# A decoder layer on eight cores: the final norm's sum of squares moved into the FFN-out epilogue, the output transposes pipelined, small loads moved to another queue

### What is the reference?

```python
mod = (silu(c) @ w_ada + b_ada)                  # six modulation vectors per request
h = rms(x, g_mix) * (1 + sc_m) + sh_m
proj = h @ w_in                                   # conv branch, spatial-gating branch, two gates
...
x = x + gt_m * (merged @ w_out)
h2 = rms(x, g_ffn) * (1 + sc_f) + sh_f
gate, up = split(h2 @ w_ffn_in)
x = x + gt_f * ((silu(gate) * up) @ w_ffn_out)
y = x * rsqrt(mean(x * x) + EPS) * g_final        # the final RMSNorm, per token
```

### What was edited?

The third FFN-out pass squares each finished block of `x1`, adds it to a running sum, and multiplies the block by the final gain, which is now held per partition. In the last stage one small matmul sums over the partitions, Ln and Exp make the reciprocal root, and nine small transposes turn it into a column per chunk. The transposes of chunk c+1 are placed ahead of chunk c's scaling, and the scaling is shared by ScalarE and VectorE. The loads of `w_conv`, `hmask` and four columns of `w_sg` move from ScalarE's queue, at the start, to SyncE's queue, behind the nine loads of x and the load of `w_sg`. The load of the gain spread over all partitions goes; a load of 8 KB at the start takes its place.

```diff
+            S.dma("sp", gnat[32:48, :], I["g_final"].rearrange("o (k p) -> (o k) p", p=128), "p_g3")
...
             S.act(cst, cst, AF.Silu)
-            wc = I["w_conv"]
-            for kk in range(3):
-                S.dma("act", C["wconvT"][:, :, kk], bass.AP(wc.tensor, kk * CD, [[1, 128], [128, 8]]), "p_wc", slow=True)
-            S.dma("act", C["hmaskB"][:], bass.AP(I["hmask"].tensor, 0, [[0, 128], [1, 1]]), "p_hm")
-            wsg = I["w_sg"]
-            W4T = C["W4T"]
-            for t4 in range(4):
-                S.dma("act", W4T[:, :, t4], bass.AP(wsg.tensor, t4 * 128, [[1, 4], [128 * 128, 8]]), "p_w4", slow=True)
...
             S.dma("sp", wsg_nat, I["w_sg"].rearrange("g t s -> t g s"), "p_wsg")
+            wc = I["w_conv"]
+            for kk in range(3):
+                S.dma("sp", C["wconvT"][:, :, kk], bass.AP(wc.tensor, kk * CD, [[1, 128], [128, 8]]), "p_wc", slow=True)
+            S.dma("sp", C["hmaskB"][:], bass.AP(I["hmask"].tensor, 0, [[0, 128], [1, 1]]), "p_hm")
+            wsg = I["w_sg"]
+            W4T = C["W4T"]
+            for t4 in range(4):
+                S.dma("sp", W4T[:, :, t4], bass.AP(wsg.tensor, t4 * 128, [[1, 4], [128 * 128, 8]]), "p_w4", slow=True)
...
                         S.tt(x1[:, m, TP:T], x1[:, m, TP:T], tmp64[:], ALU.add)
+                        if j1 == NFF:
+                            if m == 0:
+                                S.act(acc2, x1[:, m, :], AF.Square)
+                            else:
+                                S.act(sqf2, x1[:, m, :], AF.Square)
+                                S.tt(acc2 if m < KC - 1 else accb2, acc2, sqf2, ALU.add)
+                            S.act(x1[:, m, :], x1[:, m, :], AF.Identity, scale=C["gT"][:, 32 + m:33 + m])
...
+            yst = [V(R2, 16384 + i * 8192, F32, [D]) for i in range(2)]
+            def final_T(c):
+                rows = 128 if c < 8 else TS
+                banks = [0, 1, 2, 3] if c % 2 == 0 else [4, 5, 7, 6]
+                S.transposes([(PS[0:rows, banks[m // 4], (m % 4) * 128:(m % 4 + 1) * 128], x1[:, m, c * 128:c * 128 + rows])
+                              for m in range(KC)], ident, tag="yT%d" % c)
+
+            final_T(0)
+            fset = (4, 5, 7)
+            S.mms([(PS[0:2, fset[t], 0:TT[t][1]], onesbf[:, 0:2], accb2[:, TT[t][0]:TT[t][0] + TT[t][1]], True, True)
+                   for t in range(3)], tag="rmsF")
...
+                S.act(PS[0:2, fset[t], 0:n], PS[0:2, fset[t], 0:n], AF.Ln, bias=EPS, scale=1.0 / D)
...
+                S.act(rs2[:, o0:o0 + n], PS[0:2, fset[t], 0:n], AF.Exp, scale=-0.5)
+            S.transposes([(PS[0:(128 if c < 8 else TS), 6, 2 * c:2 * c + 2], rs2[:, c * 128:c * 128 + (128 if c < 8 else TS)])
+                          for c in range(9)], ident, tag="rcol")
+            S.copy("dve", rcol[:, 0:16], PS[:, 6, 0:16])
+            S.copy("dve", rcol[0:TS, 16:18], PS[0:TS, 6, 16:18])
             for c in range(9):
                 rows = 128 if c < 8 else TS
-                b0 = 4 * (c % 2)
-                S.transposes([(PS[0:rows, b0 + m // 4, (m % 4) * 128:(m % 4 + 1) * 128], x1[:, m, c * 128:c * 128 + rows])
-                              for m in range(KC)], ident, tag="yT%d" % c)
-                fq = C["fq"]
-                for q in range(4):
-                    S.act(fjunk[0:rows, q * 512:(q + 1) * 512], PS[0:rows, b0 + q, :], AF.Square, accum_out=fq[0:rows, q:q + 1])
...
-                S.act(fsd[0:rows, c:c + 1], fss[0:rows, c:c + 1], AF.Sqrt, bias=EPS, scale=1.0 / D)
-                S.recip(frs[0:rows, c:c + 1], fsd[0:rows, c:c + 1])
+                banks = [0, 1, 2, 3] if c % 2 == 0 else [4, 5, 7, 6]
+                if c + 1 < 9:
+                    final_T(c + 1)
                 y = yst[c % 2][0:rows]
                 for q in range(4):
-                    S.stt(y[:, q * 512:(q + 1) * 512], PS[0:rows, b0 + q, :], frs[0:rows, c:c + 1],
-                          gfinB[0:rows, q * 512:(q + 1) * 512], ALU.mult, ALU.mult)
+                    if q % 2 == 0:
+                        S.act(y[:, q * 512:(q + 1) * 512], PS[0:rows, banks[q], :], AF.Identity, scale=rcol[0:rows, 2 * c:2 * c + 1])
+                    else:
+                        S.ts(y[:, q * 512:(q + 1) * 512], PS[0:rows, banks[q], :], rcol[0:rows, 2 * c:2 * c + 1], None, ALU.mult)
```

More of the change, by code:

```diff
@@ L337, in build_nc @@
             ones1=sb("ones1", [1, 128]), onesbf=sb("onesbf", [128, 128], BF16),
-            gT=sb("gT", [128, 32]), gnat=sb("gnat", [32, 128]), wconvT=sb("wconvT", [128, 8, 3]),
+            gT=sb("gT", [128, 48]), gnat=sb("gnat", [48, 128]), rcol=sb("rcol", [128, 18]), wconvT=sb("wconvT", [128, 8, 3]),
             hmaskB=sb("hmaskB", [128, 1]), bT=sb("bT", [128, 96]), bnat=sb("bnat", [96, 128]),
@@ L396, in construct @@
             S.act(cst, cst, AF.Silu)
-            wc = I["w_conv"]
-            for kk in range(3):
-                S.dma("act", C["wconvT"][:, :, kk], bass.AP(wc.tensor, kk * CD, [[1, 128], [128, 8]]), "p_wc", slow=True)
-            S.dma("act", C["hmaskB"][:], bass.AP(I["hmask"].tensor, 0, [[0, 128], [1, 1]]), "p_hm")
-            wsg = I["w_sg"]
-            W4T = C["W4T"]
-            for t4 in range(4):
-                S.dma("act", W4T[:, :, t4], bass.AP(wsg.tensor, t4 * 128, [[1, 4], [128 * 128, 8]]), "p_w4", slow=True)
             S.transposes([(PS[:, 6, k * NR:(k + 1) * NR], cst[:, k * 128:(k + 1) * 128]) for k in range(KC)], ident)
             S.copy("dve", C["csilT"][:], PS[:, 6, 0:KC * NR].rearrange("p (k r) -> p k r", r=NR))
-            S.transposes([(PS[:, 7, 0:96], C["bnat"][:]), (PS[:, 7, 96:128], C["gnat"][:])], ident)
+            S.transposes([(PS[:, 7, 0:96], C["bnat"][:]), (PS[:, 7, 96:144], C["gnat"][:])], ident)
             S.copy("dve", C["bT"][:], PS[:, 7, 0:96])
-            S.copy("dve", C["gT"][:], PS[:, 7, 96:128])
+            S.copy("dve", C["gT"][:], PS[:, 7, 96:144])
             ada_state = [0]
@@ L787, in construct @@
             actb = V(R2, 34816, BF16, [16, T])
+            sqf2 = V(R2, 0, F32, [T])
+            acc2 = V(R2, 4352, F32, [T])
+            accb2 = V(R2, 8704, BF16, [T])
+            rs2 = V(R2, 10880, F32, [T])[0:2]
             sg = V(MISC, 0, F32, [2, T])
@@ L824, in construct @@
                 return
[L825 to L829, removed]
+            yst = [V(R2, 16384 + i * 8192, F32, [D]) for i in range(2)]
+            rcol = C["rcol"]
+            def final_T(c):
[3 more added lines that the diff above has]
+                              for m in range(KC)], ident, tag="yT%d" % c)
@@ new lines, in construct @@
+            final_T(0)
+            fset = (4, 5, 7)
+            S.mms([(PS[0:2, fset[t], 0:TT[t][1]], onesbf[:, 0:2], accb2[:, TT[t][0]:TT[t][0] + TT[t][1]], True, True)
+                   for t in range(3)], tag="rmsF")
+            for t in range(3):
+                o0, n = TT[t]
+                S.act(PS[0:2, fset[t], 0:n], PS[0:2, fset[t], 0:n], AF.Ln, bias=EPS, scale=1.0 / D)
+            for t in range(3):
+                o0, n = TT[t]
+                S.act(rs2[:, o0:o0 + n], PS[0:2, fset[t], 0:n], AF.Exp, scale=-0.5)
@@ L835, in construct @@
-                fq = C["fq"]
-                for q in range(4):
-                    S.act(fjunk[0:rows, q * 512:(q + 1) * 512], PS[0:rows, b0 + q, :], AF.Square, accum_out=fq[0:rows, q:q + 1])
-                S.add("dve", lambda e, c=c, rows=rows, fq=fq: e.tensor_reduce(out=fss[0:rows, c:c + 1], in_=fq[0:rows, 0:4],
-                                                                              axis=mybir.AxisListType.X, op=ALU.add),
-                      [fq[0:rows, 0:4]], [fss[0:rows, c:c + 1]])
```

### What did one profiled run look like?

The page is one execution under the profiler, slowest core; times in us unless marked ns, Lnnn a source line. Parts: engine busy times, 40 slices in busy tenths (PEclk is TensorE's granted clock), DMA queues, the critical chain, the costliest instruction groups (busy, mean ns, idle before and its releaser), DMA issues.

```text
span 2295.8 us, 31855 instructions; the slowest of 8 cores (2262.3 to 2295.8 us)
## 1 busy us (share of the span) xinstructions
PE 2040.6 (89%) x13079; PEld 1315.0 (57%) x13079; DVE 450.1 (20%) x980; ACT 288.2 (13%) x619; POOL 200.1 (9%) x193
## 2 busy tenths in 40 slices
PE   0444899999989999999993999999999999999994
PEld 0333566786656555656662666566666656666563
DVE  0113232202001111111335000022100012100135
ACT  0213101140011001111225000000000000000004
POOL 1100010100001111110000000000000000000000
PEclk9765899997889999999997999999999999999998
DMA  8899389993557988996671555455455555554523
GB/s 116 135 162 124 47 103 114 109 111 59 65 65 99 137 93 110 123 136 96 122 124 19 74 74 68 62 74 74 56 74 74 74 74 71 71 66 65 80 36 156
DMA packets 368681, 206.24 MB, mean 90 GB/s; under 512 B 7303, under 2 KB 365831, under 8 KB 366218
## 3 DMA queue, kind: packets, MB, share of 16 engines
q0 software_dynamic: 342784, 174.07, 61.5%
q1 hardware_dynamic: 22349, 30.12, 4.0%
q10 hardware_dynamic: 3408, 0.01, 0.1%
HBM read 368.42 MB, written 9.84 MB: 165 GB/s over the span
## 4 chain that ended last, share of the span: by engine, by line
PE 83%; DMA 11%; DVE 2%; issue 2%; ACT 1%; POOL 0%; DVEq 0%; ACTq 0%; POOLq 0%; SPq 0%
PE PS L216 81%; DMA ring<-w_ada 5%; DMA ring<-w_in 4%; PE PS L230 2%; DVE R L186 1%; DMA wconvT<-w_conv 1%; ACT R L183 1%; DMA R<-cvec 1%; DVE R L190 0%; DVE R L197 0%; POOL ring L238 0%; DMA W4T<-w_sg 0%; DVE R L196 0%; ACT L183 0%; POOL R L387 0%
## 5 line engine op out<-in xcount | busy, mean ns | idle before, releaser
L216 PE MATMUL PS<-R,ring 128*128 128x363 bf16 (+2 forms) x10944 | 1735.4, 320 | 62.9 <-DVE R L186 41.2
L216 PEld LDWEIGHTS PS<-R,ring 128*128 128x128 bf16 x10944 | 1068.5, 98 | 716.7 <-issue 83.1
L186 DVE TENSOR_TENSOR R<-PS,R 128x363 f32<-128x363 f32 (+5 forms) x224 | 102.4, 514 | 405.7 <-PE PS L216 393.2
L186 DVE TENSOR_TENSOR R<-PS,MISC 128x363 bf16<-128x363 f32 x132 | 62.4, 529 | 596.9 <-PE PS L216 596.9
L230 PE MATMUL PS<-ident,R 128*128 128x128 f32 (+5 forms) x456 | 76.4, 329 | 107.9 <-DVE R L196 61.5
L190 DVE SCALAR_TENSOR_TENSOR R<-PS,modT,R 128x363 f32<-128x363 f32 (+1 forms) x192 | 98.2, 567 | 314.6 <-PE PS L216 314.6
L183 ACT ACTIVATE MISC<-PS 128x363 f32<-128x363 f32 x132 | 52.9, 474 | 834.2 <-PE PS L216 834.2
L183 ACT ACTIVATE R<-PS 128x363 f32<-128x363 f32 (+5 forms) x192 | 82.9, 480 | 539.1 <-PE PS L216 425.0
L216 PE MATMUL PS<-ring,csilT 128*18 128x256 bf16 x768 | 102.7, 298 | 40.5 <-DMA ring<-w_ada 40.5
L230 PEld LDWEIGHTS PS<-ident,R 128*128 128x128 f32 (+5 forms) x456 | 66.9, 176 | 117.9 <-issue 115.7
L216 PEld LDWEIGHTS PS<-ring,csilT 128*18 128x18 bf16 x768 | 73.7, 99 | 67.2 <-issue 46.9
(11 more groups left out here) (73 smaller groups left out, 343.6 us busy)
## 6 DMA issues: line engine op xcount, KB each, us to landing
ring<-w_ada POOLq DMA_DIRECT2D x48, 1024.0 KB, 20.8
ring<-w_ffn_in POOLq DMA_DIRECT2D x44, 1024.0 KB, 9.0
ring<-w_in POOLq DMA_DIRECT2D x36, 1024.0 KB, 12.0
ring<-w_ffn_out POOLq DMA_DIRECT2D x16, 1024.0 KB, 9.9
R<-xp SPq DMA_DIRECT2D x8, 1024.0 KB, 15.8
R<-xp SPq DMA_DIRECT2D x16, 512.0 KB, 5.9
ring<-w_out POOLq DMA_DIRECT2D x8, 1024.0 KB, 11.9
yp<-R SPq DMA_DIRECT2D x8, 1024.0 KB, 3.8
```

Of the source, the lines that this page charges most:

```text
L186: return self.add("dve", lambda e: e.tensor_tensor(out=out, in0=in0, in1=in1, op=op), [in0, in1], [out], tag=tag)
L216: ins = e.matmul(o, lhsT=l, rhs=r, start=s0, stop=s1)
```

### What were the times without the change?

| what | value |
| --- | --- |
| time, median of two runs | 2362.54 us (2313.52 and 2411.56) |
| profiled execution | 2297.34 us, its span 2295.8 us |
| TensorE matmul busy | 2040.6 us (89%) |
| VectorE, ScalarE busy | 450.1 us (20%), 288.2 us (13%) |
| DMA engines busy, 40 to 50, 50 to 60, 60 to 70 us | 0.54, 0.09, 0.31 |
| squares of one chunk in the last stage | four, 0.60 us each; ScalarE takes 0.57 from one to the next |
| scaling of one chunk in the last stage | four on VectorE, 2.73 us in all |
| a square over 128x1088, and the add after it (norm before the FFN) | 1.25 us, 1.30 us |
| Ln and Exp over three tiles there, table load to the first use | 1217.28 to 1221.20 us |

### What was predicted before the run?

TensorE's matmuls set the time between the two ends and stay unchanged; gains of 10 us at the start and 10 in the last stage, together 20 from about 2300, give 2280 us, range 2255 to 2335.

### What happened to the run time?

The kernel now needs 0.89% less time.

The changed kernel takes 2280.17 us (median of 38 runs) against 2298.8 us of the kernel before (median of 37 runs). The ratio is 0.9911, with a 95% interval of 0.9893 to 0.9930, so the change saves about 20 us, 0.9%. Every ratio here leaves out the runs in which a die was slowed, so it differs a little from that of the medians.

What follows compares the result with a forecast made beforehand.

Steps and rivals of the forecast that it cites:

- 10 us at the start: Opening stage: net gain of 10 us once ScalarE's first square no longer waits behind its own queue of small transfers.
- 10 in the last stage: Last stage, nine chunks to the end: 42 us instead of 52, a gain of 10.
- a chain some 15 us earlier: Opening: without the small issues on ScalarE's queue, the chain from the first square starts some 15 us earlier.
- the loss: Opening: small loads queue on SyncE behind x and `w_sg`, delaying a product before the main matmuls; net gain 10 us.
- The first store: Last stage: 16 us to the first store, including some 7 us for sum, Ln, Exp and small transposes before scaling.
- the period of a chunk: Last stage: 3.8 us stores with two buffers bound the period near (1.4 + 3.8) / 2 = 2.6 us; eight of 2.7.
- The binding wait: Last stage: a store of 3.8 us with two buffers bounds the chunk period near 2.6 us.
- The other side that was named: Both ends gain fully, 16 and 20 us, and TensorE's kept clock some 10 more: 2251 us; chance 0.08 of over 2% faster.

### Why was the prediction right, and where its parts were not?

The forecast was 2280 us, and 2280.17 us were measured. Its two parts, 10 us at the start and 10 in the last stage, were each off by 3 to 4 us (14.2 and 7.1 were measured), in opposite directions, so the closeness of the sum is partly luck.

The main cause of the outcome is the start. Before, ScalarE could not square the first chunk of x until its own queue had issued eight small loads, five of which waited for the one before to land; until then TensorE released no weight panel, and the DMA engines ran nearly empty (0.07 busy at 50 to 60 us in the mean of the cores, 0.42 with the change). With those loads moved to SyncE's queue alone the kernel took 0.9940 of the time before (0.9914 to 0.9966), and the main matmuls began at 214.8 us instead of 229.4. With the loads put back and the new last stage kept, it took 0.9962 (0.9940 to 0.9983). The prediction named this cause. It did not say why the queue was held: mostly by waits that the helper sets between loads into interleaved columns, since their byte ranges overlap. With the loads still early but into separate stretches, with a semaphore each, the next panel left at 60.8 us instead of 67.5 from ScalarE's queue, and at 61.2 instead of 71.5 from GpSimd's. With the change it left at 57.9; about 3 us thus stay when the small loads run early without those waits. In those two runs the first chunk of x was squared 14.2 and 13.4 us after its issue, with the change 10.8. On ScalarE's queue part of that is the slow issue of the loads themselves; for the rest the small loads seem to slow x that is loaded beside them, which is read from the traces and was not tried by itself.

The Trainium skill, "DMA: Bandwidth & Descriptors", section "Anatomy of one DMA — SWDGE (gpsimd) path", says that DMA engines themselves wait on no semaphore and that any such wait sits on the issuing sequencer. By that rule a wait between two loads stops all that stands behind it on the engine. The section is on GpSimd's path, and the traces agree on both queues: in the kernel before ScalarE stood idle for 32.33 us ahead of its square, behind loads of 4 KB and less, and where the same loads with their waits were on GpSimd's queue, GpSimd stood idle for 37.64 us ahead of the second.

The size of that term was too small: the forecast was a chain some 15 us earlier, less a loss, 10 us net, and 14.2 were measured. The step that failed is the loss: 5 us were taken off for the columns of `w_sg`, now late on SyncE's queue. On six of the eight cores the product that needs them waited for VectorE as before, the slowest among them; on two it waited for the load, with 16.5 and 16.7 us idle instead of 14.3, so the loss was 0.6 us in the mean. There was a loss elsewhere which I had not seen: the load of the final gain is a third load into the same byte range, so SyncE waited for one more landing and issued x at 35.4 us instead of 26.4 (means). The first square came at 46.1 us instead of 57.5, so 11.4 us earlier and not 15; it came at 41.4 where the loads alone were moved and that load was absent. The main matmuls began equally early in both (215.1 and 214.8), so this loss did not show there. Why 11.4 us at the first square had become 14.2 at the main matmuls was not traced; two executions with the same opening differ by 2.0 us at that point.

In the last stage 10 us were forecast and 7.1 measured. The first store came as reckoned (16 us forecast; 16.4 measured as the mean from the last epilogue, which begins 0.75 us before the point that the forecast counts from). The mis-sized term is the period of a chunk: (1.4 + 3.8) / 2, taken as 2.7 us, reckoned a store at the old median of 3.8 us, and 3.1 us were measured. The medians of the stores rose only to 3.9 to 4.3 us on the eight cores, but on the slowest core the chain of waits ran through stores of 4.02, 4.27 and 5.42 us, 4.57 in the mean; with 1.4 us of scaling and 0.2 between landing, scaling and issue, half of that sum is 3.1. The stores now follow each other more closely. The binding wait was right: scaling waited for a staging buffer. With four buffers the period fell to 2.3 us, but a store then took 5.7 to 7.0 us, and only 3.2 us were left as gain (one execution).

The Trainium skill, "ScalarE: Activation LUTs", section "Table sets: the hidden batching unit", has logarithm and exponential in one set, so that the two need one table load. The trace agrees: one load of 1.28 us ahead of Ln, and none ahead of Exp.

The words "pipelined transposes" describe little of what happened. In the kernel before, too, TensorE's queue held the next chunk's transposes right behind the last ones, and the first two sets ran back to back; what held it was the release of four banks by a chain of squares, a sum, a root and 2.73 us of scaling on one engine. In the kernel before, the third set began when the first chunk had been scaled:

```profile
2250.61 2.73 DVE L190 SCALAR_TENSOR_TENSOR R<-PS,frs,R 128x512 f32<-128x512 f32 x4
...
2253.48 3.65 PE L230 MATMUL PS<-ident,R 128*128 128x128 f32 x16 [5.85 <-DVE fss L838]
```

The shorter chain per chunk, paid for by 6.2 us ahead of the first store (16.4 against 10.2), is the gain. I did not separate the fused sum from the shared scaling by a run.

The other side that was named, 2251 us by both ends gaining fully and a better clock, did not come: the mean granted clock is 0.941 to 0.949 over the cores in both profiles, and the stretch between the ends took 1997.4 and 1997.1 us.

### What carries over to other kernels?

Look at the first 60 us for an engine that computes and also issues small loads: the row of its first real work names what it stood behind. If a helper derives waits from byte ranges, lay small loads out in separate stretches, or issue them where nothing that others need stands behind them; moving them to another queue moves the waits too. When a chain of stores ends a kernel, price a store at the rate at which it will be issued, not at the old one, and by the stores on the chain of waits, not by the median.

### What did the runs show of the hardware?

Issues can be slow without any wait. With three loads of 1,024 separate words issued one behind the other on ScalarE's queue, beside panels and x, the issue of the third took 8.22 us and that of the load of half a kilobyte behind them 11.48 (slowest core; 6.9 to 11.4 and 3.4 to 15.1 over the eight). Where the first two had landed before, the issue of the half kilobyte took 0.60 us on every core. On GpSimd's queue, at 11 us, all eight issues took 5.6 us. What makes an issue wait was not tried.
